# A hybrid decoder step on eight cores: third group's loads held back at the start, the sample's two key heads in one bank, its tile moved to the last group of layer 1

## What was changed

Layer 0's groups 6 and 7 exchange widths (512 and 384 columns become 384 and 512). In layer 1, group 16 loses the sample's 128 columns (512 become 384) and the last group, 17, takes them (256 become 384). The load of h of the third group waits for the third up step, and the first pooling weights, w_out and six MLP weight tiles are issued after the second pooling window instead of after the first sum of squares. The second pooling weights are loaded at the first conversion. The planner's landing times change with that. The sample's attention takes its two key heads in one PSUM bank, and one VectorE or ScalarE operation where there were two.

```diff
 GROUPS = [
+    [["M", (0, 0, 3)], ..., [(1, 3, 4)], [(1, 7, 3)], [(1, 10, 4)], [(1, 14, 2), "S"]],
     [["M", (0, 0, 3)], ..., [(1, 3, 4)], [(1, 7, 4)], [(1, 11, 3)], [(1, 14, 2), "S"]],
-    [["M", (0, 0, 3)], ..., [(1, 3, 4)], [(1, 7, 4)], [(1, 11, 3), "S"], [(1, 14, 2)]],
 ]
...
-        self.landing = {..., ("fd", 0, 0): 80.0, ("sq", self.groups[1], 1, 0): 46.0}
+        self.landing = {..., ("fd", 0, 0): 82.0, ("sq", self.groups[1], 1, 0): 54.0}
...
-                ... "ss": [("pe", 0.6), ("dve", 2.4)],
-                "se": [("act", 1.8)], "st": [("pe", 0.3), ("act", 0.8), ("dve", 0.7)], "sv": [("pe", 0.6), ("dve", 0.6)],
-                "sa": [("pe", 0.2), ("act", 0.3), ("dve", 0.25)]}[k]
-    BANKS = {..., "ss": 2, "st": 2, "sv": 2, "sa": 2}
+                ... "ss": [("pe", 0.6), ("dve", 2.0)],
+                "se": [("act", 1.5)], "st": [("pe", 0.3), ("act", 0.65), ("dve", 0.4)], "sv": [("pe", 0.6), ("dve", 0.35)],
+                "sa": [("pe", 0.1), ("act", 0.35)]}[k]
+    BANKS = {..., "ss": 1, "st": 1, "sv": 1, "sa": 1}
...
         def ss(t, T):                                    # VectorE; its other four operations likewise
-            for kv, u in enumerate(use["ss", t, T]):
-                x = ps_t[u.bank][:, 0:256]
-                dve.tensor_tensor(out=x, in0=x, in1=masks_t[:, 2 + T, :], op=ALU.add).then_inc(V_SMSK, 1)
-                dve.tensor_reduce(out=sT[:, 0:1], in_=x, axis=AX.X, op=ALU.max).then_inc(V_SMAX, 1)
+            x = ps_t[u.bank].rearrange("p (c k) -> p c k", c=2)
+            dve.tensor_tensor(out=x, in0=x, in1=masks_t[:, 2 + T, :].unsqueeze(1).to_broadcast([128, 2, 256]), op=ALU.add).then_inc(V_SMSK, 1)
+            dve.tensor_reduce(out=sT[:, 0:2], in_=x, axis=AX.X, op=ALU.max).then_inc(V_SMAX, 1)
...
             if k == "sq":                                # GpSimd
                 squares(s[1], s[2], s[3])
-                if s == ("sq", groups[0], 1, 7):
+            elif k == "w":
+                window(s[1], s[2])
+                if s == ("w", groups[0], 1):
                     pool.dma_start(out=pw_t[:], in_=pool_w[0]).then_inc(D_PW, 16)
                     pool.dma_start(out=wout_t[:], in_=w_out[0]).then_inc(D_WOUT[0], 16)
                     for p in range(3):
                         load_up(p)
                         load_dn(p)
-            elif k == "w":
-                window(s[1], s[2])
...
             elif k == "cvt":
+                if s[1] == 0:
+                    u = use["fd", 0, 3][1]
+                    pool.wait_ge(FULL[u.bank], u.k + 1)
+                    pool.dma_start(out=pw_t[:], in_=pool_w[1]).then_inc(D_PW, 16)
...
-            elif k == "win1":
-                u = use[plan.last_in][-1]
-                pool.wait_ge(FULL[u.bank], u.k + 1)
-                pool.dma_start(out=pw_t[:], in_=pool_w[1]).then_inc(D_PW, 16)
...
         def load(g, c):                                  # SyncE
             if g.i == 1 and c == 0:
                 sp.wait_ge(D_WIN[0][2], 16)
+            if g.i == 2 and c == 0:
+                u = use["up", 2][0]
+                sp.wait_ge(FULL[u.bank], u.k + 1)
```

More of the change, by code:

```diff
@@ L27 @@
 GROUPS = [
+    [["M", (0, 0, 3)], [(0, 3, 4)], [(0, 7, 4)], [(0, 11, 4)], [(0, 15, 1), (1, 0, 3)], [(1, 3, 4)], [(1, 7, 3)], [(1, 10, 4)], [(1, 14, 2), "S"]],
     [["M", (0, 0, 3)], [(0, 3, 4)], [(0, 7, 4)], [(0, 11, 4)], [(0, 15, 1), (1, 0, 3)], [(1, 3, 4)], [(1, 7, 4)], [(1, 11, 3)], [(1, 14, 2), "S"]],
-    [["M", (0, 0, 3)], [(0, 3, 4)], [(0, 7, 4)], [(0, 11, 4)], [(0, 15, 1), (1, 0, 3)], [(1, 3, 4)], [(1, 7, 4)], [(1, 11, 3), "S"], [(1, 14, 2)]],
 ]
@@ L136, in __init__ @@
         first = self.groups[0]
-        self.landing = {("sq", first, 1, 0): 12.0, ("qkv", first.tiles[0]): 25.0, ("u", first, 0): 33.0, ("fd", 0, 0): 80.0,
-                        ("sq", self.groups[1], 1, 0): 46.0}
+        self.landing = {("sq", first, 1, 0): 12.0, ("qkv", first.tiles[0]): 25.0, ("u", first, 0): 33.0, ("fd", 0, 0): 82.0,
+                        ("sq", self.groups[1], 1, 0): 54.0}
         self.nw = {}
@@ L203, in cost @@
                 "nm": [("dve", 1.5)], "pt": [("pe", 0.5), ("act", 1.0) if st[-1] == 0 else ("dve", 0.7)], "pv": [("pe", 0.65), ("act", 0.6)],
-                "fd": [("pe", 0.45), ("act", 0.6), ("dve", 0.6)], "kc": [("pe", 0.5), ("act", 1.0)], "ss": [("pe", 0.6), ("dve", 2.4)],
-                "se": [("act", 1.8)], "st": [("pe", 0.3), ("act", 0.8), ("dve", 0.7)], "sv": [("pe", 0.6), ("dve", 0.6)],
-                "sa": [("pe", 0.2), ("act", 0.3), ("dve", 0.25)]}[k]
-    BANKS = {"rs": 1, "u": 1, "qkv": 2, "tr": 1, "trs": 2, "sc": 2, "pt": 1, "pv": 1, "op": 1, "fd": 2, "kc": 1, "ss": 2, "st": 2, "sv": 2, "sa": 2}
+                "fd": [("pe", 0.45), ("act", 0.6), ("dve", 0.6)], "kc": [("pe", 0.5), ("act", 1.0)], "ss": [("pe", 0.6), ("dve", 2.0)],
+                "se": [("act", 1.5)], "st": [("pe", 0.3), ("act", 0.65), ("dve", 0.4)], "sv": [("pe", 0.6), ("dve", 0.35)],
+                "sa": [("pe", 0.1), ("act", 0.35)]}[k]
+    BANKS = {"rs": 1, "u": 1, "qkv": 2, "tr": 1, "trs": 2, "sc": 2, "pt": 1, "pv": 1, "op": 1, "fd": 2, "kc": 1, "ss": 1, "st": 1, "sv": 1, "sa": 1}
     HELD = {"rs": "nx", "sc": "ex", "ss": "se"}
@@ L696, in build_program @@
     st_t = sbn("stat", 2, [128, 64])
-    sts_t = sbn("stats", 4, [128, 8])
+    sts_t = sbn("stats", 2, [128, 16])
     ps_all = stack.enter_context(nc.psum_tensor("ps_all", [128, 8, 512], F32))
@@ L958, in ss @@
         def ss(t, T):
-            us = use["ss", t, T]
+            u = use["ss", t, T][0]
             free(use["kc", t, T][0])
@@ L963, in ss @@
                     free(b)
-            for kv, u in enumerate(us):
-                claim(u)
+            claim(u)
+            for kv in range(2):
                 for j_ in range(4):
@@ L968, in ss @@
                     lt = qS_t[:, (kv * 16 + s_) * 32:(kv * 16 + s_ + 1) * 32]
-                    o = ps_t[u.bank][32 * j_:32 * j_ + 32, :]
+                    o = ps_t[u.bank][32 * j_:32 * j_ + 32, kv * 256:kv * 256 + 256]
                     pe.matmul(o[:, 0:128], lhsT=lt, rhs=kcT_t[:, j_, kv, :], start=True, stop=True, tile_position=(0, 32 * j_))
                     r = pe.matmul(o[:, 128:256], lhsT=lt, rhs=kS_t[:, kv, :], start=True, stop=True, tile_position=(0, 32 * j_))
-                r.then_inc(FULL[u.bank], 1)
+            r.then_inc(FULL[u.bank], 1)
         def st(t, T):
[L975 to L981, removed]
+            u = use["st", t, T][0]
+            free(use["ss", t, T][0])
+            claim(u)
+            out = ps_t[u.bank].bitcast(BF16)
+            for kv in range(2):
+                for hf in range(2):
+                    c = (kv * 2 + hf) * 128
+                    r = pe.transpose(out=out[:, c:c + 128], in_=P_t[:, (T % 2) * 2 + kv, hf * 128:(hf + 1) * 128], identity=ident_t[:])
+            r.then_inc(FULL[u.bank], 1)
         def sv(t, T):
+            u = use["sv", t, T][0]
             pe.wait_ge(D_VC[T % 2], 16 * (s_index(t, T) // 2 + 1))
-            for kv, u in enumerate(use["sv", t, T]):
-                free(use["st", t, T][kv])
-                claim(u)
+            free(use["st", t, T][0])
+            claim(u)
+            for kv in range(2):
                 pt = PT_t[:, (T % 2) * 2 + kv, :, :]
                 for j_ in range(4):
-                    dst = ps_t[u.bank][32 * j_:32 * j_ + 32, 0:64]
+                    dst = ps_t[u.bank][32 * j_:32 * j_ + 32, kv * 64:(kv + 1) * 64]
                     pe.matmul(dst, lhsT=pt[:, 0, 32 * j_:32 * j_ + 32], rhs=vc_t[T % 2][:, j_, kv * 64:(kv + 1) * 64], start=True, stop=False,
@@ L994, in sv @@
                                   tile_position=(0, 32 * j_))
-                r.then_inc(FULL[u.bank], 1)
+            r.then_inc(FULL[u.bank], 1)
         def sa(t, T):
[L998 to L1003, removed]
+            u = use["sa", t, T][0]
+            free(use["sv", t, T][0])
+            claim(u)
+            pe.transpose(out=ps_t[u.bank].bitcast(BF16)[:, 0:128], in_=a_t[:, (T % 2) * 128:(T % 2) * 128 + 128], identity=ident_t[:]).then_inc(FULL[u.bank], 1)
         pe.wait_ge(D_ID, 16)
@@ L1120, in exps @@
             if before:
-                b = use["st", before[-1], 3][1] if before[-1].kind == "S" else use["pt", before[-1], h][0]
+                b = use["st", before[-1], 3][0] if before[-1].kind == "S" else use["pt", before[-1], h][0]
                 filled(b)
@@ L1164, in se @@
             c = s_index(t, T)
-            for kv, u in enumerate(use["ss", t, T]):
[L1166 to L1170, removed]
+            u = use["ss", t, T][0]
+            sT = sts_t[T % 2]
+            act.wait_ge(V_SSNK, c + 1)
+            for kv in range(2):
+                r = act.activation(out=P_t[:, (T % 2) * 2 + kv, :], in_=ps_t[u.bank][:, kv * 256:kv * 256 + 256], func=AF.Exp,
+                                   bias=sT[:, 4 + kv:5 + kv], scale=SCALE, accum_out=sT[:, 6 + kv:7 + kv])
+            r.then_inc(FREE[u.bank], 1)
```

(51 more changed lines are left out.)

## The program it belongs to

```python
def reference(...):                       # DEPTH = 2 layers, D_MODEL = 1024, D_FF = 4096
    hp = concat([meta (16 tokens), x_prompt (2048 tokens)])   # 16 prompts
    hs = x_sample                                             # 128 sequences of 8 new tokens
    for l in range(DEPTH):
        q, k, v, u = _project(hp, ln1[l], w_in[l]); q, k = _rope(q), _rope(k)
        a = _prompt_attention(q, k, v, attn_sinks[l])         # window 128, learned sinks
        pm = _pool_mix(u, pos_p, L, pool_w[l], pool_scale[l]) # means over 2/4/8/16 tokens, then pool_w
        hp = hp + concat([a, pm]) @ w_out[l]
        hp = hp + _mlp(hp, ln2[l], w_up[l], w_down[l])        # (relu(x w_up))**2 w_down
        q, k, v, u = _project(hs, ln1[l], w_in[l]); q, k = _rope(q), _rope(k)
        a = _sample_attention(q, k, v, cache_k[l], cache_v[l], attn_sinks[l])  # 128 cached keys + 8 new
        pm = _pool_mix(concat([state_pool[l], u]), ...)
        hs = hs + concat([a, pm]) @ w_out[l]
        hs = hs + _mlp(hs, ln2[l], w_up[l], w_down[l])
    return _rmsnorm(hp)[:, 16:], _rmsnorm(hs), new k, v and pool rows of both
```

## The kernel as it stood

| | |
|---|---|
| time, median of 3 (lowest to highest) | 2827.85 us (2825.81 to 2828.48) |
| profiled execution: time / span of its slowest core | 2829.71 / 2828.1 us |
| spans of the eight cores | 2804.5 to 2828.1 us |
| mean granted TensorE clock of the slowest core | 0.969 |
| busy: TensorE, VectorE, ScalarE, GpSimd | 93%, 51%, 49%, 27% |

### One profiled run, no edit

The page is one execution under the profiler, slowest core; times in us unless marked ns, Lnnn a source line. Parts: engine busy times, 40 slices in busy tenths (PEclk is TensorE's granted clock), DMA queues, the critical chain, the costliest instruction groups (busy, mean ns, idle before and its releaser), DMA issues.

```text
span 2828.1 us, 49922 instructions; the slowest of 8 cores (2804.5 to 2828.1 us)
## 1 busy us (share of the span) xinstructions
PE 2627.0 (93%) x14692; PEld 1294.8 (46%) x14692; DVE 1440.6 (51%) x3438; ACT 1396.5 (49%) x3354; POOL 751.8 (27%) x921
## 2 busy tenths in 40 slices
PE   3499999999999999997899999999999999997997
PEld 1144444444444444454555444444444444443456
DVE  2554454636464545453455565564746474553523
ACT  1454544545454545453455455555545454643543
POOL 3223323232313221222222232314232322422211
PEclk9599999999999999998999999999999999998999
DMA  9045996866575757588645343453434344541546
GB/s 177 28 75 94 197 200 173 211 170 191 156 204 135 192 133 200 162 218 201 189 140 179 113 157 120 127 172 106 158 127 149 120 142 134 141 145 38 166 151 223
DMA packets 158307, 432.41 MB, mean 153 GB/s; under 512 B 25760, under 2 KB 57632, under 8 KB 157216
## 3 DMA queue, kind: packets, MB, share of 16 engines
q1 hardware_dynamic: 132080, 358.07, 39.2%
q0 software_dynamic: 24672, 70.53, 17.1%
q10 hardware_dynamic: 1296, 0.63, 0.1%
HBM read 446.33 MB, written 78.77 MB: 186 GB/s over the span
## 4 chain that ended last, share of the span: by engine, by line
PE 81%; DVE 5%; DMA 4%; issue 3%; POOL 3%; ACT 1%; SPq 1%; DVEq 0%; POOLq 0%; ACTq 0%
PE ps_all L810 29%; PE ps_all L796 29%; PE ps_all L936 8%; PE ps_all L840 5%; PE ps_all L828 4%; PE ps_all L897 2%; POOL s_acc L1494 2%; DMA s_h<-xT 1%; PE ps_all L884 1%; PE ps_all L913 1%; DMA s_win<-w_in 1%; DMA s_wup<-up_bf 1%; DVE s_P L1233 1%; DVE s_xm L1251 1%; DVE s_stat L1356 1%
## 5 line engine op out<-in xcount | busy, mean ns | idle before, releaser
L796 PE MATMUL ps_all<-s_xm,s_wup 128*128 128x512 bf16 (+3 forms) x4608 | 1023.2, 364 | 35.7 <-DMA s_wup<-up_bf 15.5
L810 PE MATMUL ps_all<-s_aT,s_wdn 128*128 128x512 bf16 (+3 forms) x4608 | 1020.5, 365 | 31.4 <-DVE s_h L1386 22.6
L1386 DVE TENSOR_TENSOR s_h<-s_h,ps_all 128x512 f32<-128x512 f32 (+3 forms) x720 | 462.0, 645 | 899.7 <-PE ps_all L810 729.3
L1147 ACT ACTIVATE ps_all<-ps_all 128x512 f32<-128x512 f32 (+3 forms) x576 | 317.2, 551 | 741.5 <-PE ps_all L796 741.1
L796 PEld LDWEIGHTS ps_all<-s_xm,s_wup 128*128 128x128 bf16 x4608 | 443.1, 98 | 497.2 <-issue 76.3
L810 PEld LDWEIGHTS ps_all<-s_aT,s_wdn 128*128 128x128 bf16 x4608 | 443.8, 98 | 494.9 <-issue 68.2
L1494 POOL TENSOR_TENSOR s_acc<-s_acc,s_sq 128x512 f32<-128x512 f32 (+3 forms) x270 | 319.3, 1182 | 260.6 <-ACT s_sq L1069 239.9
L1151 ACT ACTIVATE s_aT<-ps_all 128x512 bf16<-128x512 f32 (+3 forms) x576 | 324.0, 562 | 53.5 <-ACT ps_all L1147 1.1
L1069 ACT ACTIVATE s_sq<-s_h 128x512 f32<-128x512 f32 (+3 forms) x360 | 209.7, 593 | 247.0 <-DVE s_h L1386 129.1
L1494 POOL TENSOR_TENSOR s_acc<-s_sq 128x512 f32<-128x512 f32 (+3 forms) x45 | 53.0, 1179 | 758.2 <-ACT s_sq L1069 758.2
L1126 ACT ACTIVATE s_P<-ps_all,s_stat 128x256 bf16<-128x256 f32 x520 | 239.2, 480 | 14.0 <-DVE s_stat L1363 13.8
(11 more groups left out here) (125 smaller groups left out, 1758.2 us busy)
## 6 DMA issues: line engine op xcount, KB each, us to landing
s_wup<-up_bf SPq DMA_DIRECT2D x248, 512.0 KB, 3.9
s_wdn<-dn_bf SPq DMA_DIRECT2D x248, 512.0 KB, 4.6
s_wup<-w_up POOLq DMA_DIRECT2D x40, 512.0 KB, 9.0
s_wdn<-w_dn POOLq DMA_DIRECT2D x40, 512.0 KB, 12.4
s_h<-xT SPq DMA_DIRECT2D x40, 256.0 KB, 15.6
h_mid<-s_h SPq DMA_DIRECT2D x40, 256.0 KB, 10.8
s_h<-h_mid SPq DMA_DIRECT2D x40, 256.0 KB, 5.0
yT<-s_h SPq DMA_DIRECT2D x20, 512.0 KB, 3.9
```

What stands on the lines that cost most here:

```text
L796: r = pe.matmul(ps_t[u.bank][:, 0:g.n - g.c0], lhsT=wup_t[p % 3][:, k, (i % 2) * 128:(i % 2) * 128 + 128], rhs=x[:, k, g.c0:g.n], start=(k ...
L810: r = pe.matmul(ps_t[u.bank][:, 0:g.n - g.c0], lhsT=wdn_t[p % 3][:, fc, (c % 2) * 128:(c % 2) * 128 + 128], rhs=aT_t[S // 8 % 2][:, fc, 0: ...
L1147: act.activation(out=x, in_=x, func=AF.Relu).then_inc(A_RL, 1)
L1386: dve.tensor_tensor(out=h, in0=h, in1=ps_t[u.bank][:, 0:g.n - g.c0], op=ALU.add).then_inc(FREE[u.bank], 1)
```

## A guess before measuring

TensorE was taken as busy for 93% of the span, its work almost unchanged, with gains only at four idle places. 24 + 6 + 11 + 3 = 44 us less gave 2784 us, range 2760 to 2808.

## Timing with the edit

The kernel now needs 2.4% less time.

| | before | changed |
|---|---|---|
| time, median of 4 | 2828.16 us | 2761.12 us |
| ratio, 95% interval | | 0.9757 [0.9738, 0.9776] |
| profiled execution: time / span of its slowest core | 2829.71 / 2828.1 us | 2757.79 / 2756.0 us |
| spans of the eight cores | 2804.5 to 2828.1 us | 2743.8 to 2756.0 us |
| TensorE busy, mean granted clock (core 5, the slowest in both) | 2627.0 us, 0.969 | 2599.8 us, 0.982 |

A forecast was written before the change was run, and what follows sets the result against it.

The forecast's parts named there:

- the four places: Where TensorE stands idle: the start, the end of layer 0, layer 1's sample and the last 70 us; together 44 us.
- the largest forecast term: At the start, the projection at 137.5 us was to come some 24 us earlier.
- 11 us for layer 1's sample: Layer 1's late sample attention: TensorE works 14.0 of 28 us; 384 columns, earlier tile, half the small operations save 11 us.
- The last 70 us, 3 us less: Kernel's end, TensorE busy 52.9 us: 384 columns instead of 256 remove weight waits but lengthen the last norm; 3 us less.
- The start, 24 us less: Start: group 1's h lands near 50 to 54 us instead of 72.8, so the projection comes some 24 us earlier.
- The 4 us expected of the clock: Part of the start's 24 us: 4 us from a clock that falls for less long.
- the 7 MB that were to come later: Start: group 2's h (2 MB), w_out (2 MB), six weight tiles (3 MB); 32 us of transfer at 216 GB/s.
- The end of layer 0, 6 us less: End of layer 0, TensorE busy 26.4 of 45 us: MLP of 512 columns asks for weights more slowly; about 6 us.
- The way to the slower side: Weights reach fold and first up step about 25 us late, new order stalls the sample: 2835 us; chance of slower 0.03.

## Looking back

### Why the prediction was right in direction and too small in size

The forecast was 2784 us, 44 us less, with a range of 2760 to 2808; measured were 2761.12 us as the median and 2759.4 by the ratio (0.9757), about 68 us less, and the second is just under the range. The direction was right, and three of the four places gave time. One place was sized at less than half of what it gave, one gain was not foreseen at all, and the largest forecast term was too large. All stage times below are medians over the eight cores, whose median span fell by 62.7 us.

**The largest part of the gain is layer 1's sample, and its main cause is the merging of the sample's two key heads.** From the projection of group 15 to the end the kernel took 450.9 us before and 420.1 after, 30.8 less. The merging put alone on the kernel before, with old groups and old start, took 23.2 us off this stage, and 26 us off the time (ratio 0.9908; 19.6 us on the median core). In the kernel before, the sample's last step, the projection of its group and the norm after it stood in the flush (what must run before the next group's first up step), behind all the up steps that could have run beside them, and TensorE waited for each link. Merged, the sample ends earlier in the order, and steps of the MLP above fill those waits. One of its four passes shows how much shorter the chain became: on VectorE the mask, the maximum and the small operations behind it ran from 2550.29 to 2553.92 us for both heads before (3.6 us), and from 2610.61 to 2612.91 us after (2.3 us). The first and last of them, before and then after:

```profile
2550.29 0.42 DVE L1410 TENSOR_TENSOR ps_all<-ps_all,s_masks 128x256 f32<-128x256 f32 x1
...
2553.76 0.16 DVE L1418 TENSOR_TENSOR s_stats<-s_sinkc,s_stats 128x1 f32<-128x1 f32 x1 [0.30 <-DVE s_stats L1416]
```

```profile
2610.61 0.70 DVE L1412 TENSOR_TENSOR ps_all<-ps_all,s_masks 128x512 f32<-128x512 f32 x1
...
2612.75 0.16 DVE L1420 TENSOR_TENSOR s_stats<-s_sinkc,s_stats 128x2 f32<-128x2 f32 x1
```

**The step that failed: 11 us for layer 1's sample.** With the 3 us of the last 70 us, 14 were forecast for what measured 30.8. The sum took the idle 14 us of a single stretch of 28 us. On the slowest core TensorE had 33.0 us idle in the whole stage before and 9.5 after, and the clock was left out: before, it stood at 0.50 for 37 us of that stage (0.96 over all of it), after, at 1.00 throughout, and the busy time fell by another 15.5 us for practically the same matmuls.

**The reason given was only partly right.** Three causes were named in one breath: 384 columns, the tile earlier in its group, half as many operations. With the sample put back into the group before the last, all else changed, the stage takes 419.9 us against 420.1: the move is worth nothing once the heads are merged. With the heads apart again, all else changed, the stage takes 432.9 us: the rest of the change keeps 18 of the 31 us. The two remedies overlap and do not add, which a sum of terms cannot show; taken out of the changed kernel the merging is worth 12.8 us, put alone on the kernel before 23.2. And not all operations were halved: ScalarE's exponential stayed one for each head, 16 in both kernels.

**The last 70 us, 3 us less:** the wider last group saves 3.4 us up to the last down step, where TensorE's waits for weights, 4.2 us with 256 columns, are gone, and loses 3.6 us in a longer norm and store. Net nothing, for the reason stated, with the wrong size.

**The start, 24 us less:** measured 15.6. That group 1's h would come sooner was right, even too cautious: it was in by about 42 us, not 50 to 54. But the time at which h lands ceased to be the bound. On the slowest core ScalarE squares it at 63.6 us, 9.3 us earlier than before, behind group 0's work in its fixed order. The 15.6 us are those of group 0: its queries stood behind that square before, at 73.96 us, and stand ahead of it now, at 58.15 us, where they wait for VectorE. The planner puts the square there by the landing time that it is given, 54 us instead of 46; no run gave it the 42 us that came out. The 4 us expected of the clock came to less than 2: TensorE's busy time before the first projection went from 47.3 to 45.5 us. Of the 7 MB that were to come later, the third group's 2 MB counted for little: released again, with the weights still held, h of group 1 lands 2 us later and the first projection still starts at 121.0 us. Holding them even costs 4 to 6 us in groups 0 to 4 (738.9 to 741.0 us in the four runs that hold them, 735.0 without), since they then collide with the first MLP's weights: TensorE's waits for up weights there are 7.5 to 8.3 us with the hold and 2.7 without.

**The end of layer 0, 6 us less:** measured 10.2, of which 6.0 return when layer 0's widths are put back; the other 4.2 were not taken apart. The reason given, a wider MLP that asks for weights more slowly, is borne out in part. TensorE's waits for weights there went from 9.1 us to none, but with the old widths only 1.7 us of them return; most of what returns is waits for the sample's cached keys and values (9.5 us against 3.1) and the wait of the fold, the product of the pooling weights and w_out, for its pooling weights (5.7 us against 1.3).

**Not foreseen: 7 us in groups 10 to 14,** which the change does not touch. They return with layer 0's old widths (772.1 us against 764.7), and with them TensorE's old order in these groups: the planner's order in layer 1 hangs on layer 0's widths.

**The way to the slower side** did not come about: on the slowest core after the change, the fold waits 5.3 us at its longest, and the weights of the first MLP cost TensorE 5.9 us in its longest wait, not 25.

On why fewer operations helped: the Trainium skill ("VectorE: DVE Perf Modes", section "The TRN2 errata — SBUF-src ops pay a fixed extra latency per instruction") says of operations that read SBUF that a large tile pays a fixed cost once and many small tiles pay it each time. The trace agrees for the small operations on the statistics, which read SBUF: one took 0.16 us for one column and takes 0.16 us for two. The maximum reads PSUM, of which that sentence does not speak, and saves in the same way: over 256 columns it took 0.425 us and was done twice, over two times 256 it takes 0.692 us once.

On why the weights mattered and the third h did not: the Trainium skill ("DMA: Bandwidth & Descriptors", section "Queues, rings and completion order") says that a DMA engine takes turns between the queues that have work for it, packet by packet, and takes up the descriptors of one ring in order. The runs agree: group 1's h had landed by 72.2 us with the weights issued early in the other queue (and the third h behind it), by 43.6 with the third h alone behind it in its own queue, and by 41.7 with both held.

### What to carry to other kernels

Where a fixed order is flushed at a boundary, count the idle time of the whole stage and the clock with it, not one stretch of it: here taking away 23.5 us of idle time took another 15.5 us off the busy time, as the clock stayed up. Look first at the longest chain that must end before the flush; shortening it by merging small operations brought 23 us alone, and moving the sample's tile added nothing once that was done. A load that lands earlier helps only down to the next holder in the queue of the engine that uses it: h landed 31 us earlier and its first square came 9 us earlier. Look at what stands behind the waiting entry, too: here that was what gained. And one planner for the whole kernel can move time in stages that were never touched.

### What the runs showed of the hardware

- In the flush of layer 1's sample, TensorE's granted clock fell to its lower level (1.2 of 2.4 GHz) during the waits of 4.61 and 5.97 us above and one of 3.83 us behind them; a down step took 3.57 us there instead of 1.89. With these waits filled, the clock read 1.00 from the projection of group 10 to the last down step, 1169 us on core 5 (0.996 or more over the last 405 us on every core), where before the last 443 us of it stood at 0.96.
- DMAs in the same queue behind another held it up little, those in the other queue much: group 1's 2 MB of h had landed by 41.7 us with neither of them issued early, by 43.6 with another 2 MB behind it in its queue, and by 72.2 with these and 5 MB of weights early in the other queue.
- VectorE's small operations took 0.15 to 0.17 us at the median on one column and on two, and a masked add took 0.43 us over 256 columns and 0.70 us over 512.
